# Head mixes in pairs, the mean taken off by GpSimd, and a shorter hand-over at the end

**Profiler page.** The page is one execution under the profiler, slowest core; times in us unless marked ns, Lnnn a source line. Parts: engine busy times, 40 slices in busy tenths (PEclk is TensorE's granted clock), DMA queues, the critical chain, the costliest instruction groups (busy, mean ns, idle before and its releaser), DMA issues.

```text
span 494.2 us, 9199 instructions; the slowest of 8 cores (486.3 to 494.2 us)
## 1 busy us (share of the span) xinstructions
PE 469.5 (95%) x3647; PEld 369.4 (75%) x3647; DVE 363.1 (73%) x715; ACT 201.6 (41%) x274; POOL 2.7 (1%) x12
## 2 busy tenths in 40 slices
PE   7989999999999989999999889999999999999973
PEld 7989888988889989987776558865568766656752
DVE  2699878999887878879556886565665566667855
ACT  4752022211326664447335464353542433333451
POOL 0000000000000000001000000000000000000000
PEclk9999999999999999989999999999999999999996
DMA  8999866888876799856998999999979699989981
GB/s 196 310 347 256 244 185 197 215 275 201 286 228 168 226 240 250 246 175 191 246 251 240 263 317 291 300 321 299 297 230 279 197 268 323 307 234 268 212 197 67
DMA packets 35118, 121.60 MB, mean 246 GB/s; under 512 B 6772, under 2 KB 9460, under 8 KB 32708
## 3 DMA queue, kind: packets, MB, share of 16 engines
q1 hardware_dynamic: 35076, 121.02, 84.8%
HBM read 106.20 MB, written 27.34 MB: 270 GB/s over the span
## 4 chain that ended last, share of the span: by engine, by line
PE 69%; DMA 14%; DVE 8%; issue 3%; ACT 2%; SPq 2%; DVEq 0%; ACTq 0%
PE pair L678 35%; PE pair L686 14%; DMA landing<-w_units 10%; PE pair L702 7%; PE pair L868 3%; DVE w_lo L1285 3%; DMA tiles<-v_pieces 2%; DMA u_rep<-u_in 2%; PE pair L976 1%; ACT w_hi L1106 1%; PE pair L921 1%; PE pair L1004 1%; SPq L520 1%; DVE res L1399 1%; PE pair L939 1%
## 5 line engine op out<-in xcount | busy, mean ns | idle before, releaser
L1285 DVE TENSOR_TENSOR w_lo<-landing,w_hi 128x1024 fp32r<-128x1024 f32 (+1 forms) x122 | 145.8, 1202 | 29.7 <-ACT w_hi L1106 22.8
L1106 ACT ACTIVATE w_hi<-landing 128x1024 fp32r<-128x1024 f32 x118 | 123.8, 1055 | 103.7 <-PE pair L678 56.9
L678 PE MATMUL pair<-w_hi,y_hi 128*128 128x512 f32 (+2 forms) x176 | 73.7, 419 | 2.7 <-DVE w_lo L1285 2.7
L678 PE MATMUL pair<-w_lo,y_hi 128*128 128x512 f32 (+2 forms) x176 | 69.4, 394 | 0.0
L678 PE MATMUL pair<-w_hi,y_lo 128*128 128x512 f32 (+2 forms) x176 | 69.3, 394 | 0.0
L1349 DVE SCALAR_TENSOR_TENSOR acc<-u_in,vec_sb,acc 128x358 f32<-128x358 f32 (+1 forms) x160 | 57.4, 444 | 0.0
L686 PE MATMUL pair<-x_hi,w_hi 128*128 128x260 f32 x256 | 53.2, 289 | 2.3 <-DVE w_lo L1285 1.8
L686 PE MATMUL pair<-x_lo,w_hi 128*128 128x260 f32 x256 | 52.1, 286 | 0.0
L686 PE MATMUL pair<-x_hi,w_lo 128*128 128x260 f32 x256 | 52.0, 285 | 0.0
L678 PEld LDWEIGHTS pair<-w_hi,y_hi 128*128 128x128 f32 (+2 forms) x176 | 30.2, 171 | 22.1 <-issue 7.8
L686 PEld LDWEIGHTS pair<-x_hi,w_hi 128*128 128x128 f32 x256 | 40.0, 191 | 3.7 <-DVE w_lo L1285 2.0
(11 more groups left out here) (198 smaller groups left out, 661.4 us busy)
## 6 DMA issues: line engine op xcount, KB each, us to landing
landing<-w_units SPq DMA_DIRECT2D x118, 512.0 KB, 7.3
kept<-cache SPq DMA_DIRECT2D x36, 480.0 KB, 7.2
u_rep<-u_in SPq DMA_DIRECT2D x32, 283.0 KB, 6.1
tiles<-k_pieces SPq DMA_DIRECT2D x6, 1024.0 KB, 10.4
tiles<-v_pieces SPq DMA_DIRECT2D x6, 1024.0 KB, 9.1
kept<-cache SPq DMA_DIRECT2D x8, 504.0 KB, 16.4
u_in<-xu SPq DMA_DIRECT2D x8, 290.0 KB, 8.7
res<-xy SPq DMA_DIRECT2D x1, 1536.0 KB, 13.0
```

Source lines behind the costliest of these rows:

```text
L678: mm = pe.matmul(out, *ops, start=first and q == 0, stop=last and q == 2)
L1106: act.activation(w_hi[:, n % RING, :], land(n), ACT.Copy).then_inc(hi_done, 1)
L1285: return dve.tensor_tensor(out, x, hi_.bitcast(F32), ALU.subtract)
```

**Old kernel.**

- time, median of 3 (lowest to highest): 495.2 us (493.44 to 496.54)
- the profiled execution's own time: 495.94 us
- its span, slowest core (all cores): 494.2 us (486.3 to 494.2)
- TensorE (PE) busy: 469.5 us, 95%
- weight loads (PEld) busy: 369.4 us, 75%
- VectorE (DVE) busy: 363.1 us, 73%
- ScalarE (ACT) busy: 201.6 us, 41%
- GpSimd (POOL) busy: 2.7 us, 1%
- the chain that ended last: PE 69%, DMA 14%, DVE 8%, issue 3%, ACT 2%, SyncE's queue 2%
- DMA: 121.60 MB, 246 GB/s in the mean

**Task.**

```python
def conv_mixer(x, buf, w_in, dw_w, dw_b, ln_g, ln_b, w_out):
    a, gl, z = jnp.split(jnp.einsum('btd,de->bte', x, w_in), 3, axis=-1)
    u = a * jax.nn.sigmoid(gl)
    u_all = jnp.concatenate([buf, u], axis=1)
    c = depthwise_causal_conv(u_all, dw_w)              # width 31
    c = layer_norm(c + dw_b, ln_g, ln_b)
    return jnp.einsum('bte,ed->btd', jax.nn.silu(c) * jax.nn.silu(z), w_out)

def dilated_attn_mixer(x, kv_bufs, p0, w_in, w_out):
    # q, k, v of the groups (128, 1), (512, 4), (2048, 16), each with 16 heads of 64; and z
    # per head slot: softmax over each group, outputs merged with weights ~ their denominators
    y = jnp.einsum('bte,ed->btd', o * jax.nn.silu(z), w_out)
    return y, new_kv                                    # the caches, moved on by the new rows

for i in range(2):
    f = (conv_mixer, dilated_attn_mixer)[i](y)
    y = layer_norm(4 ** 0.25 * y + f, norm_g[i], norm_b[i])
```

**Modification.**

- Mixes: two heads are mixed at a time, with the values as the stationary operand, so that the outputs come out with channels on the partitions (`o_part`); the four steps that transposed the outputs fall away. The reciprocal sums (`share`) are spread over the partitions by two small matmuls a pair and multiplied in when the pair's bank is read.
- The last pair's share is multiplied with silu(z) ahead (`weigh_z`), and its gate is a step of its own (`GATES`, `gate_last`); the last two output units run their first halves before that.
- The first layer's LayerNorm: GpSimd adds the negative mean to the eight chunks.
- The LayerNorm after it: 3 and 10 dummy matmuls instead of 6 and 14; the last square goes before a weight conversion; one conversion of VectorE moves back; the first unit of layer 1 takes all products that need `y_hi` alone first.
- SyncE: the second load of the input (`res<-xy`, 1.5 MB) goes from the second to the fifth turn of the loop, and what needs it on ScalarE and VectorE moves back a turn; five cache copies leave the late turns of layer 1, one of them to layer 0, and the last four copies wait each for one of the last weight conversions on ScalarE.

```diff
 RING = 4
-FILL = (6, 14)
+FILL = (3, 10)
...
 COPY_RUNS = 64
-COPY_AT = {n: 1 + (n >= 12) for n in range(4, U_Z0)} | {n: 1 for n in range(U_Z0, U_OUT0)} \
+COPY_AT = {n: 1 + (n == 9 or n >= 12) for n in range(4, U_Z0)} | {n: 1 for n in range(U_Z0, U_OUT0)} \
     | {n: n % 2 for n in range(U_OUT0, U_L1)}
-COPY1_AT = {1, 5, 9, 55, 57, 59, 61, 70, 73, 76, 77, 78, 79, 80, 81, 83}
+COPY1_AT = {1, 3, 5, 55, 57, 59, 62, 66, 71, 74, 77}
...
 HEAD_AT = {r: i for i, r in enumerate((50, 53, 56, 58, 60, 62, 64, 66, 70, 73, 76, 77, 78, 79, 80, 81, 82, 83))}
-OUT_TICK = {5: 0, 9: 1, 13: 2, 17: 3}
+OUT_TICK = {2 * j + 3: j for j in range(KC)}
+GATES = ((0, 1), (2, 3), (4, 5), (6,), (7,))
...
-def o_cols(h):
-    return B[2][0:NOWN, h % 4 * HD:(h % 4 + 1) * HD]
+def o_cols(j):
+    return B[2][:, j % 2 * NOWN:(j % 2 + 1) * NOWN]
...
             load_rep((n - 4) // 2)
+        if n == 4:
+            sp.dma_start(res[:, :, :], d["xy"]).then_inc(xy_in, 16)
         load_unit(n + LAND)
-        if n == 1:
-            sp.dma_start(res[:, :, :], d["xy"]).then_inc(xy_in, 16)
...
         ahead += 1
-    copy_next(len(COPIES))
+
+    for left in range(3, -1, -1):
+        sp.wait_ge(hi_done, UNITS - left)
+        copy_next(1)
...
             k = 2 * u + c
+            if r == 0:
+
+                pe.wait_ge(y_hi_done, k + 1)
+                at = slice(c * HALF, (c + 1) * HALF)
+                for x, w in ((y_hi, w_hi), (y_hi, w_lo), (y_lo, w_hi)):
+                    if x is y_lo:
+                        pe.wait_ge(y_lo_done, k + 1)
+                    for (a, size), out in zip(rows(b), outs):
+                        mm = pe.matmul(out[0:size, :], x[:, k, a:a + size], w[:, n % RING, at],
+                                       start=k == 0 and x is y_hi and w is w_hi, stop=False)
+                continue
...
                               ident[0:NOWN, 0:NOWN])
+        if h % 2:
+
+            pe.wait_ge(share_done, h // 2 + 1)
+            for par in range(2):
+                mm = pe.matmul(B[6][par * HD:(par + 1) * HD, SHARE_COLS],
+                               share[0:NOWN, h - 1 + par:h + par].to_broadcast([NOWN, HD]),
+                               ident[0:NOWN, 0:NOWN], start=True, stop=True)
...
-    def mix(h):
-
-        pe.wait_ge(pt_out, h + 1)
-        slot = tick_slot[h + 2]
+    def mix(j):
+
+        pe.wait_ge(pt_out, 2 * j + 2)
+        slot = tick_slot[2 * j + 3]
...
         pe.wait_ge(new_out, keys_taken(slot))
-        if h >= 4 and h % 4 == 0:
-            pe.wait_ge(o_out, h // 4)
-        if h % (HEADS // 2) == 0:
-            pe.wait_ge(evac, STEP[("v2", h // 8)] + 1)
-        cols = slice(h * HD, (h + 1) * HD)
+        if j:
+            pe.wait_ge(o_out, j)
+        if j % (KC // 2) == 0:
+            pe.wait_ge(evac, STEP[("v2", j // 4)] + 1)
         for at, (g, col, n) in enumerate(PT_CHUNKS):
-            v = v12[:, g - 1, cols] if g else v0[0:n, at, cols]
-            mm = pe.matmul(o_cols(h), probsT[0:n, h % 2, at, :], v, start=at == 0, stop=at == NPT - 1)
+            for par in range(2):
+                h = 2 * j + par
+                cols = slice(h * HD, (h + 1) * HD)
+                v = v12[:, g - 1, cols] if g else v0[0:n, at, cols]
+                mm = pe.matmul(o_cols(j)[par * HD:(par + 1) * HD, :], v, probsT[0:n, par, at, :],
+                               start=at == 0, stop=at == NPT - 1)
...
-    def turn_outputs(u):
-
-        pe.wait_ge(o_out, u + 1)
-        pe.wait_ge(*(BANK7["out", u] if u < 3 else (mid_done, 3)))
-        for c in range(2):
-            mm = pe.transpose(ot_bank(u)[:, c * NOWN:(c + 1) * NOWN], o_tok[0:NOWN, (2 * u + c) * P:(2 * u + c + 1) * P],
-                              ident[0:NOWN, 0:NOWN])
-        mm.then_inc(ot_done, 1)
-
-    def project_out(x):
+    def project_out(x, parts=(0, 1)):
         n, (u, half) = U_OUT + x, divmod(x, 2)
-        if u % 2 == 0 and half == 0:
+        if u % 2 == 0 and half == 0 and 0 in parts:
             pe.wait_ge(mids_lo_done, u // 2 + 1)
-        if half == 0:
+        if half == 0 and u < 3:
...
         wait_lo(pe, n)
-        for c in range(2):
+        for c in parts:
             k = 2 * u + c
+            if half == 0 and u == 3:
+                pe.wait_ge(mid_lo_done, 4 + c)
...
                         slice(c * HALF, (c + 1) * HALF), True)
-        mm.then_inc(unit_used, 1)
+        if 1 in parts:
+            mm.then_inc(unit_used, 1)
...
             score(i)
+        if i in OUT_TICK:
+            mix(OUT_TICK[i])
...
             turn_probs(i - 1)
-        if i >= 2:
-            mix(i - 2)
...
             gather_sample()
-        if r in OT_AT:
-            turn_outputs(OT_AT[r])
     project_out(4)
-    turn_outputs(3)
     project_out(5)
-    project_out(6)
-    project_out(7)
+    project_out(6, (0,))
+    project_out(7, (0,))
+    project_out(6, (1,))
+    project_out(7, (1,))
...
                 square(0, k)
-        if n == 2:
+        if n == 3:
...
         act.wait_ge(unit_used, U_OUT0 + m + 1)
+        if m == KC - 1:
+            square(1, KC - 1)
...
             act.activation(warm[:, :], eps[:, :], ACT.Sqrt)
-    square(1, KC - 1)
...
         g, b = vec[:, k, V_G0:V_G0 + 1], vec[:, k, V_B0:V_B0 + 1]
-        act.activation(y_hi[:, k, LIVE], res[:, k, LIVE], ACT.Identity, bias=b, scale=g)
+        act.activation(y_hi[:, k, LIVE], res[:, k, LIVE], ACT.Identity, bias=b, scale=g).then_inc(y_hi_done, 1)
...
     def mid_high(u):
-        ks = slice(2 * u, 2 * u + 2)
+        ks = slice(GATES[u][0], GATES[u][-1] + 1)
...
             sample_high(1)
+    mid_high(3)
     hi(U_OUT + 7)
-    mid_high(3)
+    mid_high(4)
...
     pool.memset(ones[:, :], 1.0).then_inc(made, 1)
+    for k in range(KC):
+
+        pool.wait_ge(mean_out, 2)
+        pool.wait_ge(sq_done, k + 1)
+        pool.tensor_tensor(res[:, k, LIVE], res[:, k, LIVE], neg_mean[:, LIVE], ALU.add).then_inc(moved, 1)
...
-    def inverse(i, meanwhile):
+    def inverse(i):
...
         dve.tensor_tensor(std[:, LIVE], B[5][:, LIVE], std[:, LIVE], ALU.subtract).then_inc(var_done, 1)
-        dve.wait_ge(mean_out, 2 * i + 2)
-        for k in range(meanwhile):
-            move(i, k)
...
         taps(j)
+        if j == 1:
+            input_low(0)
+            input_low(1)
...
             center(0, k)
-        for k in (0, 1) if j == 0 else (j + 1,) if j + 1 < KC else ():
-            input_low(k)
+        if 1 <= j < KC - 1:
+            input_low(j + 1)
...
-    inverse(0, 2)
+    inverse(0)
...
         if k + 2 < KC:
-            move(0, k + 2)
...
                 add_ahead(m + 1)
-            lo(U_OUT0 + 4 + m)
+            if m < KC - 2:
+                lo(U_OUT0 + 4 + m)
...
     move(1, 1)
+    lo(U_L1 + 2)
...
         if h >= 2:
-            dve.wait_ge(av_done, h - 1)
+            dve.wait_ge(av_done, h // 2)
...
         dve.tensor_copy(x[0:n, last, :], T[0:n, last, :])
-        dve.tensor_copy(x[:, last + 1:, :], T[:, last + 1:, :]).then_inc(pt_out, 1)
+        mm = dve.tensor_copy(x[:, last + 1:, :], T[:, last + 1:, :])
+        if h % 2:
+            if h >= 5:
+                dve.wait_ge(o_out, h // 2 - 1)
+            mm = dve.tensor_copy(share_T[:, h // 2 % 2, :], B[6][:, SHARE_COLS])
+        mm.then_inc(pt_out, 1)
...
-    def outputs_take(u):
-
-        heads, cols = slice(4 * u, 4 * u + 4), slice(4 * u * HD, 4 * (u + 1) * HD)
-        dve.wait_ge(s_exp, 4 * u + 4)
-        dve.reciprocal(share[0:NOWN, heads], total[0:NOWN, heads]).then_inc(share_done, 1)
-        dve.wait_ge(share_done, u + 1)
-        dve.wait_ge(av_done, 4 * u + 4)
-        dve.tensor_tensor(o_tok[0:NOWN, cols].rearrange("p (h e) -> p h e", e=HD),
-                          B[2][0:NOWN, 0:4 * HD].rearrange("p (h e) -> p h e", e=HD),
-                          share[0:NOWN, heads].unsqueeze(2).to_broadcast([NOWN, 4, HD]), ALU.mult).then_inc(o_out, 1)
+    def shares(j):
+
+        dve.wait_ge(s_exp, 2 * j + 2)
+        dve.reciprocal(share[0:NOWN, 2 * j:2 * j + 2], total[0:NOWN, 2 * j:2 * j + 2]).then_inc(share_done, 1)
+
+    def outputs_take(j):
+
+        dve.wait_ge(av_done, j + 1)
+        dve.wait_ge(pt_out, 2 * j + 2)
+        dve.tensor_tensor(o_part[:, j, :], o_cols(j), share_T[:, j % 2, :], ALU.mult).then_inc(o_out, 1)
...
     def gate_outputs(u):
-        ks = slice(2 * u, 2 * u + 2)
-        if u % 2 == 0:
-            dve.wait_ge(z_done, KC + 1 + u // 2)
-        dve.wait_ge(ot_done, u + 1)
-        dve.tensor_tensor(mid[:, ks, 0:NOWN], ot_bank(u)[:, 0:2 * NOWN].rearrange("p (k n) -> p k n", k=2),
-                          zT[:, ks, 0:NOWN], ALU.mult).then_inc(mid_done, 1)
+        ks = slice(GATES[u][0], GATES[u][-1] + 1)
+        dve.wait_ge(z_done, KC + 1 + u // 2)
+        dve.wait_ge(o_out, GATES[u][-1] + 1)
+        dve.tensor_tensor(mid[:, ks, 0:NOWN], o_part[:, ks, :], zT[:, ks, 0:NOWN], ALU.mult).then_inc(mid_done, 1)
+
+    def weigh_z():
+
+        dve.wait_ge(z_done, KC + 2)
+        dve.wait_ge(pt_out, HEADS)
```

(34 more changed lines are left out.)

**Forecast.** The prediction took TensorE, busy 95% of the span, to bound the kernel. It summed 495.2 - 4 (end) - 1.5 (second LayerNorm) - 2 (mix) - 0.2 (first LayerNorm) = 487.5 us, range 482.5 to 492.5.

**Outcome.** Run time went up by 0.96%.

| | before | changed |
|---|---|---|
| median, lowest to highest of 8 runs each, same chip | 496.59 us (493.29 to 511.19) | 500.43 us (497.98 to 513.05) |
| ratio, 95% interval | | 1.0096 [1.0062, 1.0130] |
| span of the profiled execution, slowest core (all cores) | 494.2 us (486.3 to 494.2) | 496.1 us (487.6 to 496.1) |

The forecast was 487.5 us, in a range of 482.5 to 492.5. The profiled execution of the changed kernel is the fastest of its eight.

What follows compares the result with a forecast made beforehand.

Steps and rivals of the forecast that it cites:

- strongest way to the other side: Copies left to the end and ScalarE waiting for the later second input load delay the end beyond the savings: 497 us.
- GpSimd's part: First layer's LayerNorm: TensorE hardly waits there, so freeing VectorE gives 0.2 us; GpSimd starts early enough even if slower.
- The end: Last matmuls: closing TensorE's 2.65 us idle gap saves 2.5 us, six or seven slow matmuls 1.5 us; together 4 us.
- The LayerNorm between the layers: Second LayerNorm: fewer dummy matmuls and a first unit that starts on y_hi alone save about 1.5 us.
- The mixes: Attention mix of 16 heads: pairs of matmuls should overlap, less weight loads and new share matmuls; 2 us saved.
- weight landings pace some of this stretch: In the mix, arriving weights set the pace of part of it, one reason the saving was put at only 2 us.

**Why the prediction was wrong.**

**The main cause of the loss is the place of two cache copies in layer 1.** The change moves copies to turns 62 and 66 of SyncE's loop, where SyncE's one queue issues them directly ahead of loads of value tiles (1 MB each, for the attention). In the changed kernel the sixth of these tiles landed 9.7 to 13.1 us after its issue instead of 7.7 to 8.9, TensorE stood 0.8 to 3.6 us on every core near 425 us, and on five of eight cores the granted clock then fell to its lower level, 1.2 GHz. The stretch between two of ScalarE's weight conversions around this place, at 420.4 and 429.1 us in the mean before, shows the price: it takes 8.8 us on every core before, 9.8 to 10.5 on the three cores of the changed kernel whose clock stayed up, 12.6 to 15.1 on the five others, and 8.8 again on every core of the changed kernel with its late copies put back. Moving only these two copies in the kernel before made it 0.75% slower (ratio 1.0075 [1.0040, 1.0110]), moving the one to turn 66 alone 0.52% slower. Putting the changed kernel's five late copies back at turns of before took it from 1.0096 to 1.0005.

The step that failed: the forecast counted TensorE work taken out and TensorE waits closed, and no wait that the change could open. It looked at copies only where they leave, at the end, and as its strongest way to the other side named copies left to the end and the input load at the start. It did not ask, for every turn that a copy moves to, what stands behind it in the queue. Neither of the two places it feared is where the time went: the mean core of the changed kernel reached the end of layer 0's gates 0.3 us earlier than before, and the last four copies landed 3.6 to 5.8 us after their issue, ahead of the end. The Trainium skill, in "DMA: Bandwidth & Descriptors", section "Queues, rings and completion order", says that on each DMA engine descriptors of one queue are consumed in ring order; the trace agrees, since a tile's load behind a copy landed some 3 us later than one that follows weights (in the mean of the cores 11.7 against 8.4 us after issue).

**GpSimd's part: VectorE lost time instead of gaining it.** The forecast held that freeing VectorE of eight additions would give 0.2 us, and that a slower GpSimd would still be early enough. It was early enough, and VectorE still lost: while GpSimd added (about 1.0 us a chunk alone, 1.3 to 2.0 beside VectorE), VectorE's instructions with two operands in the on-chip memory were stretched, those of 0.55 us to between 1.11 and 1.35 and one of 1.22 to 2.02. Those with one such operand kept their time: the reciprocal 2.50 us, the variance's subtraction, which reads TensorE's accumulators, 0.54. VectorE lost about 3.0 us by this, on the path to the first output projection. It saved some 0.4 us for each later addition (a chunk without one goes round in 1.60 instead of 1.97 us), and two of the eight had lain in a wait anyway. TensorE's wait there grew from 1.95 to 2.7 us, on every core of every profile with GpSimd's additions. The Trainium skill, in "SBUF — State Buffer", section "SBUF: two separate sides", says that an instruction of VectorE with two inputs there and one of GpSimd that reads it hold a shared pair of ports in turn, each for its whole length; the trace agrees, with 0.55 against 1.11 to 1.35 us.

What this cost in time is only bounded. Giving the mean back to VectorE took the changed kernel from 1.0096 to 1.0061, and with the copies already back from 1.0005 to 0.9970: 0.35% both times, with intervals that overlap. GpSimd's additions alone in the kernel before gave 1.0007 [0.9983, 1.0032]. The clock falls behind this wait in some profiles and not in others, on six of eight cores in the changed kernel and on none in the kernel before, but also on four and six of eight in the changed kernel where VectorE had the mean back and the wait was 1.95 us, and on two and one of eight in the kernel before with two copies or one moved. So that part of the loss can't be put down to GpSimd, and why it varies stays open.

**The savings came, but smaller.** With both parts undone (the five late copies at turns of before, the mean taken off by VectorE) the changed kernel ran at 0.9970 [0.9947, 0.9992] of before, about 1.5 us less, where 7.7 had been forecast. One profiled execution of that kernel and one of the kernel before, mean of the eight cores, differ by 2.4 us. Term by term:

- The end: forecast 4 us, and next to nothing came of that term. From the same weight conversion on VectorE, at 435.4 us before, to the end it takes 53.1 instead of 54.5 us, but 1.2 of this is the saving of the mixes (third point). The gap of 2.65 us and the slow matmuls behind it were read from the slowest core, where eight matmuls were slow and not the six or seven of the forecast. Of the eight cores, one other had a gap of 1.86 us there and six had none over 1 us; only one core's clock fell. In the mean TensorE's idle time in this part went from 1.5 to 0.8 us, and the tail took that back: from the start of the last matmul to the end it is 8.2 us before and 8.8 after, on every core within 0.1. In the new order the last two units' second halves come last, so the first half of the output is complete three matmuls before the end instead of six, and the last LayerNorm starts that much later behind TensorE.
- The LayerNorm between the layers: forecast 1.5 us, seen 0.4 (from its last input to the copy of y: 20.0 to 19.6 us). TensorE did start its first unit 1.4 us sooner (10.5 to 9.1 us from that input), but two units on it needs the copy of the finished y, and VectorE and ScalarE make the eight chunks of y at their own pace, one every 1.2 to 1.7 us. TensorE waited there, 0.6 to 1.45 us on the changed kernel's cores. The head start was handed back at the next thing that needs all of y.
- The mixes: forecast 2 us, seen about 2.3. Counted from each matmul's start to the next one's, without idle time, the mixes took 6.8 instead of 11.6 us of TensorE and the transposes of the outputs, 0.5 us, are gone; the new share matmuls took 2.3 us, and the transposes of the probabilities beside them 0.7 more. Of this, 1.1 us falls between the conversions at 337.2 and 435.4 us (a stretch of 98.2 us before and 97.2 after) and the rest behind. The forecast feared that weight landings pace some of this stretch; TensorE was idle in it for 0.8 us before, and none of that was a wait for a weight.

**What to carry to other kernels.**

When transfers share one queue, moving one is a change to everything behind it: for every new place, look up the next load in the queue and the time until its tile is used. A wait read on the slowest core is not worth its length on the others; look at the same wait on all cores before it goes into a sum. A step that starts sooner saves only what the next step that needs all of its result can use. And work that is moved to GpSimd is not free for VectorE while both read the same memory.

**What the runs showed of the hardware that was not expected.**

The stretch shows as busy time of VectorE: a multiplication of 0.55 us is recorded as 1.11 to 1.35 us beside GpSimd's additions, with no wait in the profile, so that busy shares hide it and only the mean time of one instruction gives it away. And a wait of TensorE of 0.8 to 3.6 us can cost more than its length: after the one at 425 us the granted clock was 0.53 from 427 to 434 us, and a matmul of 0.39 us took 0.63.
